# Own-token weight products of a hybrid encoder layer: split fp32r halves in 128 columns against unsplit fp32 in two 64-column tiles, with 35 weight slots instead of 19

### Which function is being tuned?

```python
n = rmsnorm(h, norm_mix_g)
proj = n @ w_in                       # DeltaNet q,k,v,z and gates; attention q,k,v
y = concat(gated_deltanet(...), windowed_attention(...))        # 2048 wide
h = h + y @ w_out                                               # 2048 x 2048
h = h + memory_cross_attn(rmsnorm(h, norm_x_g), rmsnorm(mem, norm_mem_g),
                          w_q_mem, w_kv_mem, w_o_mem)           # 2048 x 512, 2048 x 1024, 512 x 2048
f = rmsnorm(h, norm_ffn_g)
h = h + (silu(f @ w_gate) * (f @ w_up)) @ w_down                # 2048 x 5632, twice, and 5632 x 2048
return rmsnorm(h, norm_final_g)
```

### What was edited?

All 312 own products use the fp32 tile as it landed. Nothing is split for them: neither weights (no `w_hi`, `w_lo`) nor the tokens' operand. Each tile takes two fp32 matmuls with 64 stationary columns; one half of 512 columns goes to PSUM rows 0 to 63 (column tile at 0), the other to rows 64 to 127 (column tile at 64). For `w_out`, `w_o_mem` and `w_down` the two halves are different output columns, so nothing is left to be joined; for `w_q_mem`, gate and up they are different inputs of the sum, and the transposes join them as before.

- A slot comes free when its product is done (`mm_done`), and slots become 35: 9 new from own tile 7 (SP waits for `y_tr`), 5 from tile 22 (for `sy_tr`, the transposes of L1413), 8 from tile 27 (for the last product of the memory's kv), among them the memory of `w_hi` and `w_lo`.
- Landing semaphores are 16 in a circle; each load also waits until the load 16 before has landed.
- The residual loses `cb` and `dup`: VectorE adds the PSUM bank to `h`, which now holds different columns in rows 0 to 63 and 64 to 127 (two transfers of 256 KB each). The squares of both halves are joined by a small matmul (`ss`). `np` is gone.
- In a feed-forward block `ue` (the up sum's copy) stands right behind the up tiles, `fh` is gone. `gfin` is loaded just ahead of the first down tile, behind a wait for the memory's attention (`mo`).

```diff
-R_RAW, R_W, R_M = 6, 3, 6
-GROWTH = {N_MKV + R_RAW: 7, N_OUT + 7: 3, N_OUT + 16: 3}
+R_RAW, R_W, R_M, N_IN = 6, 3, 6, 16
+GROWTH = {N_MKV + R_RAW: 7, N_OUT + 7: 9, N_OUT + 22: 5, N_OUT + 27: 8}
...
     def w_load(sp, n, src):
-        slot, _, last = RING[n]
-        if last >= 0:
+        _, last = RING[n]
+        if last >= N_OUT:
+            sp.wait_ge(S("mm_done"), last + 1)
+        elif last >= 0:
             sp.wait_ge(S("lo_done"), last + 1)
         elif n == N_MKV + R_RAW:
             sp.wait_ge(S("mm_done"), N_MKV)
         elif n == N_OUT + 7:
-            sp.wait_ge(S("o_sum"), PAIRS)
-            sp.wait_ge(*once("qt"))
-        elif n == N_OUT + 16:
-            sp.wait_ge(S("ysw"), PAIRS)
-        sp.dma_start(raw_tile(n), src).then_inc(S(f"w_in{slot}"), 16)
+            sp.wait_ge(*once("y_tr"))
+        elif n == N_OUT + 22:
+            sp.wait_ge(*once("sy_tr"))
+        elif n == N_OUT + 27:
+            sp.wait_ge(S("mm_done"), N_OUT)
+        if n >= N_IN:
+            sp.wait_ge(*landed(n - N_IN))
+        sp.dma_start(raw_tile(n), src).then_inc(landed(n)[0], 16)
...
+    def w_whole(pe, n):
+
+        pe.wait_ge(*landed(n))
+        return raw_tile(n)
+
+    def pass_halves(pe, w, bank, x_left, x_right, start, stop):
+
+        for half, x_half in enumerate((x_left, x_right)):
+            ins = pe.matmul(ps[bank][half_rows[half], :], x_half, w[:, half * 512:(half + 1) * 512], start=start, stop=stop)
+        return ins.then_inc(S("mm_done"), 1)
...
     def residual_events(r):
...
+    one = lambda kind, b: (kind, 2 * r + b)
+    if r == 2:
+        return [[one("add", 0)], [one("sq", 0)]], [one("add", 1), one("sq", 1), ("ss", r), ("rs", r), one("out", 0), one("out", 1)]
+    return [[one("add", 0)], [], [one("tr", 0)], [one("sq", 0)]], [[one("add", 1)], [], [one("tr", 1)], [one("sq", 1)], [], [("ss", r), ("rs", r)]]
...
     for j in range(FF_BLOCKS):
         for e in range(8):
-            if j < FF_BLOCKS:
-                out.append(("g", 8 * j + e))
-            if j == 0 and e < len(behind) - 1:
-                out += behind[e + 1]
-            if 0 < j < FF_BLOCKS and e == 1:
-                out += [("ue", j - 1), ("ft", j - 1)]
-            if 0 < j < FF_BLOCKS and e == 4:
-                out.append(("fh", j - 1))
...
+            out.append(("g", 8 * j + e))
+            if j == 0:
+                out += behind[e] if e < len(behind) else []
+            elif e == 1:
+                out.append(("ft", j - 1))
+        for e in range(8):
             out.append(("up", 8 * j + e))
-            if e == 1:
+            if e == 0:
                 out.append(("ge", j))
-        if 0 < j < FF_BLOCKS:
+        out.append(("ue", j))
+        if j:
             for e in range(8):
                 out.append(("dn", 8 * (j - 1) + e))
...
+        if kind == "add":
+            dve.wait_ge(S("mm_done"), (N_QM, N_FFN, N_END)[r] - (0 if b else (8, MH, 4)[r]))
...
+            h_ = Q["h"][:, b, :]
+            dve.tensor_tensor(h_, h_, ps[b][:, :], ALU.add).then_inc(S("h_add"), 1)
```

More of the change, by code:

```diff
@@ L294, in own_events @@
     return out + tiles[:KD + KD // 2] + beside(tiles[KD + KD // 2:], ahead) + beside(query, behind)
-RESIDUAL = ("cb", "add", "tr", "np", "sq", "rs", "out")
+RESIDUAL = ("add", "tr", "sq", "ss", "rs", "out")
 def residual_events(r):
[L302 to L313, removed]
+    one = lambda kind, b: (kind, 2 * r + b)
+    if r == 2:
+        return [[one("add", 0)], [one("sq", 0)]], [one("add", 1), one("sq", 1), ("ss", r), ("rs", r), one("out", 0), one("out", 1)]
+    return [[one("add", 0)], [], [one("tr", 0)], [one("sq", 0)]], [[one("add", 1)], [], [one("tr", 1)], [one("sq", 1)], [], [("ss", r), ("rs", r)]]
 def beside(tiles, groups):
@@ L347, in ffn_events @@
                 if j == FF_BLOCKS - 1 and e == 1:
-                    out += [("ue", j), ("ft", j)]
-                if j == FF_BLOCKS - 1 and e == 4:
-                    out.append(("fh", j))
+                    out.append(("ft", j))
     down = [("dn", 8 * (FF_BLOCKS - 1) + e) for e in range(8)]
     ahead, behind = residual_events(2)
-    return out + down[:4] + beside(down[4:], ahead) + behind[0]
+    return out + down[:4] + beside(down[4:], ahead) + behind
 def ffn_tile(kind, e):
@@ L525, in __call__ @@
         def __call__(self, upto):
[L526 removed]
+            while self.n <= min(upto, N_OUT - 1):
                 self.step(self.n)
@@ L531, in step @@
         def step(n):
-            slot, count, _ = RING[n]
-            act.wait_ge(S(f"w_in{slot}"), 16 * count)
+            act.wait_ge(*landed(n))
             if n >= R_W:
@@ L1273, in vector_residual @@
-    def vector_residual(dve, kind, e, st):
-        r, b = divmod(e, 4)
-        k = slice(4 * b, 4 * b + 4)
-        if kind == "cb" and b % 2:
-            dve.wait_ge(S("mm_done"), product_done(r, b))
-            if r:
-                dve.wait_ge(S("h_sq"), e - 3)
-            dve.tensor_copy(Q["cb"][:, b, :], ps[b][:, :]).then_inc(S("cb_ev1"), 1)
-        elif kind == "add":
+        r, b = divmod(e, 2)
+        if kind == "tr":
+            pe.wait_ge(S("h_add"), e + 1)
+            bank = ps[3 if b else 7]
+            for c in range(4):
+                ins = pe.transpose(bank[:, c * P:(c + 1) * P], Q["h"][:, b, c * P:(c + 1) * P], ident)
+            ins.then_inc(S("h_tr"), 1)
+        elif kind == "ss":
+            pe.wait_ge(S("h_sq"), 2 * e + 2)
+            total = ps[(5, 2, 3)[e]][:, 0:1]
+            for half in range(2):
+                ins = pe.matmul(total, dup, st[:, half:half + 1], start=half == 0, stop=half == 1)
+            ins.then_inc(S("h_ss"), 1)
```

282 lines of the change are left out of this document (106 added, 176 removed).

### Where does the old version spend its time?

The page is one execution under the profiler, slowest core; times in us unless marked ns, Lnnn a source line. Parts: engine busy times, 40 slices in busy tenths (PEclk is TensorE's granted clock), DMA queues, the critical chain, the costliest instruction groups (busy, mean ns, idle before and its releaser), DMA issues.

```text
span 1143.8 us, 16550 instructions; the slowest of 8 cores (1135.9 to 1143.8 us)
## 1 busy us (share of the span) xinstructions
PE 986.1 (86%) x6384; PEld 720.2 (63%) x6384; DVE 794.6 (69%) x1157; ACT 636.2 (56%) x899; POOL 127.9 (11%) x224
## 2 busy tenths in 40 slices
PE   3898999999989988889899887888889888887886
PEld 2676777777767765669787545455556555555553
DVE  5865564746565576864565894878898877887777
ACT  5552424343352536661345775777777766776666
POOL 5521111111021102010700000000000000000000
PEclk9999999999999997979999997989998989998989
DMA  8521212121121238864546997899999999999992
GB/s 249 177 70 59 81 43 84 50 77 56 56 70 56 62 110 272 242 202 142 163 157 198 303 324 257 246 326 317 341 324 328 331 326 329 332 327 335 326 323 83
DMA packets 66781, 233.08 MB, mean 204 GB/s; under 512 B 9296, under 2 KB 9552, under 8 KB 65488
## 3 DMA queue, kind: packets, MB, share of 16 engines
q1 hardware_dynamic: 66704, 232.03, 64.0%
HBM read 231.48 MB, written 0.52 MB: 203 GB/s over the span
## 4 chain that ended last, share of the span: by engine, by line
PE 43%; DVE 21%; ACT 16%; DMA 11%; issue 7%; SPq 1%; ACTq 0%; DVEq 0%
DVE w_lo L542 11%; ACT w_hi L536 9%; DMA w_more<-w_g 7%; PE ps L552 7%; PE ps L622 6%; PE ps L553 5%; PE ps L560 5%; PE ps L563 3%; PE ps L561 3%; PE ps L1498 3%; DMA w_raw<-w_dn 2%; DMA w_raw<-w_g 2%; DVE kT L1020 2%; DVE vT L1020 1%; PE ps L730 1%
## 5 line engine op out<-in xcount | busy, mean ns | idle before, releaser
L542 DVE TENSOR_TENSOR w_lo<-w_raw,w_hi 128x1024 fp32r<-128x1024 f32 (+1 forms) x212 | 245.5, 1169 | 122.4 <-ACT w_hi L536 121.4
L542 DVE TENSOR_TENSOR w_lo<-w_more,w_hi 128x1024 fp32r<-128x1024 f32 x220 | 263.0, 1223 | 38.9 <-ACT w_hi L536 37.1
L536 ACT ACTIVATE w_hi<-w_raw 128x1024 fp32r<-128x1024 f32 (+1 forms) x212 | 209.0, 991 | 105.7 <-PE ps L587 54.0
L536 ACT ACTIVATE w_hi<-w_more 128x1024 fp32r<-128x1024 f32 x220 | 231.5, 1058 | 54.3 <-PE ps L553 34.0
L552 PE MATMUL ps<-w_hi,np 128*128 128x512 f32 x368 | 172.4, 469 | 25.3 <-DVE w_lo L542 22.6
L553 PE MATMUL ps<-w_lo,np 128*128 128x512 f32 x368 | 154.4, 420 | 0.0
L560 PE MATMUL ps<-xhl,w_hi 128*128 128x512 f32 x256 | 119.5, 467 | 21.9 <-DVE w_lo L542 21.3
L552 PEld LDWEIGHTS ps<-w_hi,np 128*128 128x128 f32 x368 | 75.9, 206 | 95.1 <-DVE w_lo L542 69.2
L561 PE MATMUL ps<-xhl,w_hi 128*128 128x512 f32 x256 | 102.8, 401 | 0.0
L563 PE MATMUL ps<-xhl,w_lo 128*128 128x512 f32 x256 | 102.6, 401 | 0.0
L552 PE MATMUL ps<-w_hi,hp 128*128 128x512 f32 x176 | 79.5, 452 | 8.7 <-DVE w_lo L542 6.9
(11 more groups left out here) (343 smaller groups left out, 1718.5 us busy)
## 6 DMA issues: line engine op xcount, KB each, us to landing
w_more<-w_up SPq DMA_DIRECT2D x62, 512.0 KB, 18.6
w_more<-w_down SPq DMA_DIRECT2D x61, 512.0 KB, 19.0
w_more<-w_g SPq DMA_DIRECT2D x57, 512.0 KB, 18.0
w_raw<-w_dn SPq DMA_DIRECT2D x64, 384.0 KB, 3.5
w_raw<-w_g SPq DMA_DIRECT2D x31, 512.0 KB, 18.8
w_raw<-w_down SPq DMA_DIRECT2D x27, 512.0 KB, 19.3
w_raw<-w_up SPq DMA_DIRECT2D x26, 512.0 KB, 18.1
w_more<-w_out SPq DMA_DIRECT2D x23, 512.0 KB, 8.2
```

Source lines behind the costliest of these rows:

```text
L536: act.activation(w_hi[:, n % R_W, 0:wide(n)], raw_tile(n), ACT.Copy).then_inc(S("hi_done"), 1)
L542: dve.tensor_tensor(w_lo[:, n % R_W, 0:wide(n)], raw_tile(n), w_hi[:, n % R_W, 0:wide(n)].bitcast(F32), ALU.subtract).then_inc(S("lo_done" ...
```

### How long did it take before?

| | us |
|---|---|
| median of 3 runs | 1147.29 |
| lowest, highest | 1146.71, 1151.75 |
| the profiled execution's own time | 1145.56 |
| its span, from the first to the last instruction of the slowest core (core 3) | 1143.8 |
| spans of the other cores | 1135.9 to 1143.6 |

### Did it help?

Change in run time: -3.2%.

| | us |
|---|---|
| changed kernel, median of 4 runs | 1112.76 (1110.13 to 1114.72) |
| kernel before, median of 4 runs beside it | 1148.24 (1146.71 to 1151.75) |
| ratio | 0.968, 95% interval 0.9654 to 0.9707 |
| the profiled execution's own time | 1112.08 |
| its span (core 6), and those of the other cores | 1110.3; 1096.6 to 1110.2 |

The change is faster by 35.5 us. Forecast were 1108.0 and a gain of 39. Some executions of either kernel are some per cent longer, with a lower clock on one die or both, and the ratios leave these out. From the page after: the lines of the 40 slices on the clock and the transfers (a slice is 27.8 us), and the new product's costliest group.

A forecast was written before the change was run, and what follows sets the result against it. Transfers were taken to bound the kernel: `y_tr` 601.6 + 1.6 + 490.6 for 307 loads + 1 gap = 1094.8; last tile 1.5 and end 8.2 give 1104.5, profiled 1106.3, median 1108.0 us; range 1097 to 1121.

The forecast's parts named there:

- from there to the last landing: Transfers behind `y_tr`: 1.6 us start, 307 loads of 1.60 us (490.6 us) and a 1 us gap, ending at 1094.8.
- last tile: TensorE after the last landing: three steps of 0.43 us and the drain, 1.5 us.
- last product to the end: Kernel's end: 10.97 us before; joins, copies and waits go, a one-column matmul and a handover come, 8.2 us.
- its events stay where they are: Stage ahead of the own products, unchanged: `y_tr` at 601.6, `sy_tr` at 629.1, own tile 0 at 632.1 us.
- Two matmuls side by side: TensorE on own tiles: two column tiles work at the same time, 0.86 to 1.0 us where tiles wait in slots.
- The weight loads: TensorE on own tiles: loads of 0.138 us stay hidden; by the skill's rule a tile would take over 2 us.
- The gaps go: Transfers before own tile 0 (11.4 us lost) and around the attention (12.0 us lost): slots and faster consumption keep them going.
- The 1 us at 629: Transfers: tiles 22 to 34 come at 629.1, when tile 21 has just landed; 1 us put down for a gap.
- When TensorE reaches its stages: TensorE: `w_out` through at about 661, `w_q_mem` at 669, attention's new end about 683, feed-forward start about 693 us.
- B: Rival: TensorE becomes the bound, column tiles in a row or clock at 1.2 GHz, 1.72 us a tile; 1232 us, chance 0.07.
- C: Rival: slots don't close the gaps before 632 us (7 us) and at the attention; 1115 to 1127 us, chance 0.07.
- D: Rival: transfers get faster, 341 GB/s, with more loads under way and no splits beside them; 1089 us, chance 0.06.

The follow-up runs named there:

- experiment 9: No kernel edited: cores of one batch's changed kernel compared by early clock; `y_tr` through at 608.2 us on core 0 (clock 0.81), 599.2 on core 3.
- experiment 1: Changed kernel with both halves of each own product in the same column tile; 1227.8 us, ratio 1.0644 to the kernel before.
- experiment 2: Changed kernel with 19 slots as before, in place of 35; 1123.4 us, ratio 0.9733 to the kernel before.
- experiments 7, 8: Changed kernel with four `y_tr` slots sooner: 1117.0 us; with those and all 35 slots in order of release: 1110.2 us, again 1107.79.

### Why was the prediction right, and where it missed?

| step | forecast | measured, core 6 |
|---|---|---|
| `y_tr` through | 601.6 | 608.4 |
| from there to the last landing | 493.2 (1.6 + 490.6 + 1) | 492.5, to the start of the last tile |
| rate | 328 GB/s | 332 from 780 to 1070 us, 327 on the whole way |
| last tile | 1.5 | 1.1 |
| last product to the end | 8.2 | 8.3 |
| span | 1104.5 | 1110.3 |

- **The step that missed is "its events stay where they are: `y_tr` at 601.6".** It came 6.8 us later. The stage ahead has the same instructions, but on four cores it ran at a granted clock of 0.81 for 160 us, and the slowest core is one of those. The profile that I had built on has no such core, and I took its clock for the kernel's. The gain is 35.5 us (33.6 to 39.7 by the ratio's interval) and not 39.3, in part for another reason: I had counted from core 3, which takes 542.2 us from `y_tr` on, where the second trace of the kernel before has 536.4 to 539.7. A median run of it seems rather to be 608 + 539 = 1147 (argued from its clocks, experiment 9), near the 1143.8 that I counted from only because two differences cancel in part.
- **From `y_tr` to the last landing: right, but two misses cancel.** The 307 loads at 332 GB/s would take 484.8 us, 5.8 less than forecast. The other 7.7 us of the 492.5 are start, gap and end, where I had 2.6: the share is 0.40 in the first 3.6 us behind `y_tr` and 0.68 from 1095 to 1101 us. That the sum fits to 0.7 us is luck.
- **Two matmuls side by side: right.** 0.84 us a tile at the full clock and 0.96 at a partly lowered one, against 0.86 to 1.0 forecast, and 1.75 with one column tile (experiment 1). For a lone tile I was wrong: I let only the middle two of four records overlap, 1.29 us. The four records take 1.08 with the last one's drain. This is the 0.4 us at the end.
- **The weight loads: right.** The rule that only different row groups hide a weight load (the Trainium skill, "TensorE: Matmul & The Clock Gate", Part 3, The mechanism) would have put a tile over 2 us. Here 16 tiles take 0.96 us each with their 64 weight loads, so the trace disagrees. In experiment 1 the records of a single column tile start every 0.436 us, loads included, which is `dup`'s price.
- **The gaps go: right, but for one of them by another cause.** Of the two reasons that I gave for transfers that never stop at the attention, the 35 slots are not needed (experiment 2). The 1 us at 629 is seen: 0.93 from 628 to 632, and 0.2 to 1.8 us by the shares of the 24 cores. I called it small, which it is; that `sy_tr` is a limit of its own I didn't see. With it in place four sooner slots gain nothing, with both out of the way they gain 7 us (experiments 7, 8).
- **When TensorE reaches its stages: off, without cost.** The first product behind the attention came at 694.6 us on core 6 (686.9 on core 3), not at 683. The clock was 0.84 and 0.68 from 640 to 720. The transfers covered it, share 1.00.
- **Rivals.** B did not happen and its price was right. Of C, only the gap's dent. B's argument that a lower clock soon ends when TensorE is busy did not hold for the level of 0.81, which stayed from 720 to 780 us with TensorE busy 57 of 60. D did not happen: 332 GB/s without splits beside them. More loads under way, its other condition, did not come about: a load takes 18.7 to 19.3 us to land (medians of the page after), about 12 under way as before, though 16 are allowed. What holds them at 12 is open. The limit of 358 GB/s that the Trainium skill gives ("DMA: Bandwidth & Descriptors", Bandwidth) is not reached in any slice of the page, the highest is 346.
- **Slips in the working that change nothing.** The late slices of the earlier trace rows lie at 317 to 335 GB/s beside the 341, not at 326 to 336. B's sum is 1228.1, not 1228.5. B is priced at 1.72 us a tile; by the rule on weight loads, named as its sum, it would be some 2.3 (1.72 + 4 x 0.138). With 0.02 of B's 0.07 near no change, 0.05 is left for slower and not 0.06.

### What carries over to other kernels?

When transfers run at a share of 1.00, find the event that releases the first load of that stretch and count from it: end = event + loads x time of one + the tail. Then ask which event would hold the queue if that one came sooner, since a queue in strict order has several heads, and order the slots by the time at which they come free. A profiled execution is one draw: compare its clock by stretch and by core with the clocks of the other runs before building on its absolute times.

### What did the hardware show that I had not expected?

- **A granted clock of 0.81 on pairs of cores** (0 and 1, 2 and 3, and so on) from about 25 to 187 us, in some executions. It costs 9 to 10 us at `y_tr`, by the means of the cores with and without it in three traces of the changed kernel. The same level shows behind own tile 0 (0.81 from 720 to 780 on core 6). The Trainium skill ("TensorE: Matmul & The Clock Gate", Part 1, Seeing it yourself) has a peak-current limiter at 13/16 of the clock, 81.2 %, that takes the whole die. The level agrees with the trace; here two cores of a die had it while the other two, with the same work, did not.
- **Loads of 64 partitions run at 205 GB/s** at a DMA share of 1.04, against 332 for 128 partitions.
- **Four 512-column fp32 records in two column tiles with 64 rows each take no longer than two**: 0.84 us at a clock of 1.00, against 1.75 in one column tile.
